# Where the norm of x is applied ahead of an input projection, and the order of turns and products there

### What does this kernel compute?

```python
def rms_norm(x, g):
    y = x * rsqrt(mean(x * x, axis=-1) + RMS_EPS)
    return y * g

hn = rms_norm(h, norm_mix_g)          # (1024, 1024)
proj = hn @ w_in                      # (1024, 1024) @ (1024, 2560)
q, k, v, su, sv = split(proj, 512 columns each)
# then: norm and rotation of q and k, differential attention, spatial gating of gelu(su), gelu(sv),
# output projection, residual, second norm, 32 experts with routing, residual
```

### What was edited?

The gain `norm_mix_g` is loaded as a column per part of the inner dimension and multiplied into w_in in the two splits. The projection takes raw x, so `xs` and its scaling are gone; the inverse root is a scale of ScalarE's evacuation of each result. The squares run on ScalarE during the steps 0 to 3. Turns come in pairs, and after each pair one token tile's products of the first four steps follow. The splits of steps 0 to 3 and the loads of their weights come earlier, between tiles of x; the gates' matrix `wsm` is loaded and masked ahead of the small loads, and the gain's load is issued by ScalarE.

```diff
...
@@ -367,9 +367,12 @@
                  (router[:, :, 0:NG], router_group_w[0].rearrange("(k p) n -> p k n", p=P)),
                  (router[:, :, NG:], router_expert_w[0].rearrange("(k p) n -> p k n", p=P)),
                  (gcol[:, :], norm_ffn_g.rearrange("l (k p) -> p (l k)", p=P)),
-                 (wsm[:, :, :], sgu_w[0].rearrange("g t s -> t g s")),
                  (bs[:, :], sgu_b[0].rearrange("g t -> t g")),
                  (posi[:, :], positions[0].rearrange("(t p) -> p t", p=P))]
+
+        def early_weights(t):
+
+            return {0: (0, 1), 1: (2,), 2: (3,)}.get(t, ())
 
         def done_groups(u):
 
@@ -449,16 +452,23 @@
 
         @block.sync
         def _(sp):
-            sp.dma_start(gmix[:, :], norm_mix_g.broadcast_to([P, D])).then_inc(gmix_in, 16)
+            def load_w(s):
+
+                sp.dma_start(w_raw[:, s % RAW, :], w_slice(s)).then_inc(w_in_sem[s % RAW], 16)
+
             for t in range(T):
                 sp.dma_start(xin[:, t, :], x_t[t]).then_inc(x_in[t], 16)
-            for s in range(STEPS):
+                if t < RING // 2:
+                    load_w(2 * t)
+                    load_w(2 * t + 1)
+            sp.dma_start(wsm[:, :, :], sgu_w[0].rearrange("g t s -> t g s")).then_inc(ws_in, 16)
+            for s in range(RING, STEPS):
                 if s == RAW:
                     for dst, src in SMALL:
                         sp.dma_start(dst, src, allow_slow_non_contiguous=True).then_inc(small_in, 16)
                 if s >= RAW:
                     sp.wait_ge(w_lo_done, s - RAW + 1)
-                sp.dma_start(w_raw[:, s % RAW, :], w_slice(s)).then_inc(w_in_sem[s % RAW], 16)
+                load_w(s)
 
             sp.wait_ge(w_used, STEPS)
             sp.dma_start(wo_raw[:, :, :], w_out[0].rearrange("(k p) n -> p k n", p=P)).then_inc(wo_in, 16)
@@ -538,13 +548,13 @@
                 link(pool.tensor_scalar(dst, src, 1.0 / n, EPS, ALU.mult, ALU.add))
                 return pool.tensor_tensor(dst, dst, half[:, 0:dst.shape[1]], ALU.pow)
 
+            pool.wait_ge(ws_in, 16)
+            pool.affine_select(out=wsm[:, :, :], in_=wsm[:, :, :], compare_op=ALU.is_ge, fill=0.0, base=0,
+                               pattern=[[0, G], [-1, P]], channel_multiplier=1).then_inc(ws_masked, 1)
             for t in range(T):
                 pool.wait_ge(ss_ready, t + 1)
                 rstd(rs[:, t:t + 1], ss[:, t:t + 1], D).then_inc(rs_ready, 1)
             pool.wait_ge(small_in, 16 * len(SMALL))
-
-            pool.affine_select(out=wsm[:, :, :], in_=wsm[:, :, :], compare_op=ALU.is_ge, fill=0.0, base=0,
-                               pattern=[[0, G], [-1, P]], channel_multiplier=1).then_inc(ws_masked, 1)
 
             pool.tensor_scalar(gq[:, :], gq[:, :], DH ** -0.5, None, ALU.mult).then_inc(consts_done, 1)
             pool.tensor_scalar(gatt[:, :], gatt[:, :], 1.0 - LAMBDA_INIT, None, ALU.mult).then_inc(consts_done, 1)
@@ -718,11 +728,13 @@
 
         @block.scalar
         def _(act):
+            act.dma_start(gmix[:, :], norm_mix_g.rearrange("l (k p) -> p (l k)", p=P),
+                          allow_slow_non_contiguous=True).then_inc(gmix_in, 16)
+
             def copy(dst, src):
                 return nc.scalar.activation(dst, src, ACT.Copy)
 
             def square_x(t):
-                act.wait_ge(x_in[t], 16)
                 if t:
                     act.wait_ge(ss_ready, t)
                 nc.scalar.activation(sq1[:, :], xin[:, t, :], ACT.Square,
@@ -732,20 +744,16 @@
                 act.wait_ge(w_in_sem[s % RAW], 16 * (s // RAW + 1))
                 if s >= RING:
                     act.wait_ge(w_used, s - RING + 1)
-                copy(w_hi[:, s % RING, :], w_raw[:, s % RAW, :]).then_inc(w_hi_done, 1)
-
-
-            for t in range(3):
-                square_x(t)
+                nc.scalar.activation(w_hi[:, s % RING, :], w_raw[:, s % RAW, :], ACT.Copy,
+                                     scale=gmix[:, s % KD:s % KD + 1]).then_inc(w_hi_done, 1)
+
+            act.wait_ge(gmix_in, 16)
             for t in range(T):
-                if t + 3 < T:
-                    square_x(t + 3)
+                for s in early_weights(t):
+                    split_w(s)
                 act.wait_ge(x_turned, t + 1)
                 copy(hn_hi[:, :, P * t:P * t + P], PS[2 + t % 2][:, :].rearrange("p (k n) -> p k n", n=P))\
                     .then_inc(hn_hi_done, 1)
-                if EARLY - 1 <= t <= EARLY:
-                    for s in range(RING // 2):
-                        split_w(RING // 2 * (t - EARLY + 1) + s)
 
             act.wait_ge(rope_arg, 2)
             nc.scalar.activation(sn[:, :, :], ang[:, 2], ACT.Sin).then_inc(sin_done, 1)
@@ -761,14 +769,19 @@
                     else:
                         act.wait_ge(w_used, KD * (j + 1))
                     dst = {SV: sv, SU: su, Q: q, K: k, V: v}[j]
-                    nc.scalar.activation(dst[:, t, :], bank(t), ACT.Gelu if j in (SV, SU) else ACT.Copy)\
-                        .then_inc(acc_out, 1)
+                    nc.scalar.activation(dst[:, t, :], bank(t), ACT.Gelu if j in (SV, SU) else ACT.Copy,
+                                         scale=rs[:, t:t + 1]).then_inc(acc_out, 1)
 
             for s in range(STEPS):
                 if s % KD == KD - 1:
+                    if s < KD:
+                        act.wait_ge(rs_ready, T)
                     evacuate(s // KD)
                 if s + RING < STEPS:
                     split_w(s + RING)
+                if s < T // 2:
+                    square_x(2 * s)
+                    square_x(2 * s + 1)
 
             for t in range(T):
                 act.wait_ge(qk_turned, t + 1)
@@ -1023,13 +1036,6 @@
 
             dve.wait_ge(gmix_in, 16)
 
-            def scale_x(t):
-                dve.wait_ge(rs_ready, t + 1)
-                if t >= 2:
-                    dve.wait_ge(x_turned, t - 1)
-                dve.scalar_tensor_tensor(out=xs[:, t % 2, :], in0=xin[:, t, :], scalar=rs[:, t:t + 1],
-                                         in1=gmix[:, :], op0=ALU.mult, op1=ALU.mult).then_inc(xs_ready, 1)
-
             def lower(dst, turned, hi, t):
 
                 return dve.tensor_tensor(dst[:, :, P * t:P * t + P],
@@ -1038,18 +1044,15 @@
 
             def split_w(s):
                 dve.wait_ge(w_hi_done, s + 1)
-                dve.tensor_tensor(w_lo[:, s % RING, :], w_raw[:, s % RAW, :], w_hi[:, s % RING, :].bitcast(F32),
-                                  ALU.subtract).then_inc(w_lo_done, 1)
-
-            scale_x(0)
+                dve.scalar_tensor_tensor(out=w_lo[:, s % RING, :], in0=w_raw[:, s % RAW, :],
+                                         scalar=gmix[:, s % KD:s % KD + 1], in1=w_hi[:, s % RING, :].bitcast(F32),
+                                         op0=ALU.mult, op1=ALU.subtract).then_inc(w_lo_done, 1)
+
             for t in range(T):
-                if t + 1 < T:
-                    scale_x(t + 1)
+                for s in early_weights(t):
+                    split_w(s)
                 dve.wait_ge(hn_hi_done, t + 1)
                 lower(hn_lo, PS[2 + t % 2][:, :], hn_hi, t).then_inc(hn_lo_done, 1)
-                if EARLY - 1 <= t <= EARLY:
-                    for s in range(RING // 2):
-                        split_w(RING // 2 * (t - EARLY + 1) + s)
 
 
             dve.wait_ge(ws_turned, 1)
@@ -1451,14 +1454,15 @@
 
 
             for t in range(T):
-                pe.wait_ge(xs_ready, t + 1)
+                pe.wait_ge(x_in[t], 16)
                 if t >= 2:
                     pe.wait_ge(hn_lo_done, t - 1)
-                turn(PS[2 + t % 2][:, :], xs[:, t % 2, :]).then_inc(x_turned, 1)
-                if t >= EARLY:
+                turn(PS[2 + t % 2][:, :], xin[:, t, :]).then_inc(x_turned, 1)
+                if t % 2:
+                    pe.wait_ge(hn_lo_done, t // 2 + 1)
                     for s in range(RING):
                         pe.wait_ge(w_lo_done, s + 1)
-                        project(s, t - EARLY)
+                        project(s, t // 2)
             pe.wait_ge(ws_masked, 1)
             pe.wait_ge(hn_lo_done, T)
             for g in range(G):
```

More of the change, by code:

```diff
@@ L113, in build @@
         at_gmix = at_const[0]
-        gmix = const("gmix", [P, D], F32)
+        at_const[0] += 4 * KB
         gffn = const("gffn", [P, D], F32)
@@ L129, in build @@
         gcol = const("gcol", [P, KD], F32)
+        gmix = const("gmix", [P, KD], F32)
         posi = const("posi", [P, T], I32)
@@ L172, in build @@
         xin = place("xin", [P, T, D], F32, B + 40 * KB)
-        xs = place("xs", [P, 2, D], F32, B + 16 * KB)
         sq1 = place("sq1", [P, D], F32, B + 24 * KB)
@@ L284, in build @@
         dve_step, pool_step = sem("dve_step"), sem("pool_step")
-        ws_out = sem("ws_out")
+        ws_in, ws_out = sem("ws_in"), sem("ws_out")
         made, sin_done, lam_exp, ws_masked, ws_turned, rope_arg, lam_dot = (
```

(4 more changed lines are left out.)

### What did one profiled run look like?

One profiled execution on the slowest core, in us unless ns is written; L12 is line 12 of the kernel. 1 busy time (PEld: TensorE's weight loads), 2 busy tenths in 40 slices (PEclk: granted clock), 3 DMA queues, 4 the chain that ended last, 5 costly groups with the idle time before them and its releaser, 6 DMA issues.

```text
span 1219.5 us, 15203 instructions
## 1 busy us (share of the span) xinstructions
PE 1095.0 (90%) x5344; PEld 897.0 (74%) x5345; DVE 825.3 (68%) x798; ACT 667.2 (55%) x804; POOL 365.5 (30%) x450
## 2 busy tenths in 40 slices
PE   5999999979996999972899999999999999999940
PEld 3888888846884768862688888888888888888830
DVE  5413136664666543459489889888998998988826
ACT  5222122043675443223377878777787878887720
POOL 4028129940175434102022222122122212122210
PEclk7999999995998999985899999999999999999975
DMA  8211110030000010142799999999999999999729
GB/s 281 80 52 51 45 52 9 1 138 17 19 20 34 19 35 22 66 180 101 263 353 378 387 391 380 394 408 380 405 401 380 385 380 387 372 368 365 282 95 396
DMA packets 67612, 267.38 MB, mean 219 GB/s; under 512 B 16112, under 2 KB 16752, under 8 KB 50672
## 3 DMA queue, kind: packets, MB, share of 16 engines
q1 hardware_dynamic: 56624, 245.82, 52.6%
q0 software_dynamic: 9792, 16.80, 3.7%
q10 hardware_dynamic: 1152, 4.19, 0.8%
HBM read 259.96 MB, written 25.69 MB: 234 GB/s over the span
## 4 chain that ended last, share of the span: by engine, by line
PE 80%; DVE 7%; POOL 6%; ACT 3%; DMA 2%; issue 2%; POOLq 0%; SPq 0%; ACTq 0%; DVEq 0%
PE ps L1564 12%; PE ps L1566 12%; PE ps L1565 12%; PE ps L1730 10%; PE ps L1438 7%; PE ps L1735 5%; PE ps L1529 4%; PE ps L1448 4%; PE ps L1450 4%; PE ps L1449 4%; PE ps L1559 2%; POOL rp L577 2%; POOL inv L539 2%; PE ps L1661 1%; DVE ew_lo L1357 1%
## 5 line engine op out<-in xcount | busy, mean ns | idle before, releaser
L722 ACT ACTIVATE ew_hi<-ew_raw 128x2048 fp32r<-128x2048 f32 x198 | 374.6, 1914 | 82.7 <-DMA ew_raw<-in_expert_w_up 47.7
L1357 DVE TENSOR_TENSOR ew_lo<-ew_raw,ew_hi 128x2048 fp32r<-128x2048 f32 x132 | 296.5, 2289 | 33.7 <-ACT ew_hi L722 33.0
L1564 PE MATMUL ps<-ew_hi,xT_hi 128*128 128x512 f32 x528 | 210.6, 399 | 8.4 <-DVE ew_lo L1357 4.8
L1566 PE MATMUL ps<-ew_hi,xT_lo 128*128 128x512 f32 x528 | 207.2, 392 | 0.0
L1565 PE MATMUL ps<-ew_lo,xT_hi 128*128 128x512 f32 x528 | 206.9, 392 | 0.0
L1364 DVE TENSOR_TENSOR ew_lo<-ew_raw,ew_hi 128x2048 fp32r<-128x2048 f32 x66 | 149.7, 2290 | 19.8 <-ACT ew_hi L722 19.4
L661 POOL COPY idx<-slots 128x1 int32 (+1 forms) x33 | 42.5, 1287 | 294.3 <-ACT y L722 294.3
L1448 PE MATMUL ps<-w_hi,hn_lo 128*128 128x512 f32 x320 | 126.4, 395 | 1.2 <-DVE w_lo L1041 1.2
L1450 PE MATMUL ps<-w_hi,hn_hi 128*128 128x512 f32 x320 | 125.5, 392 | 0.0
L1449 PE MATMUL ps<-w_lo,hn_hi 128*128 128x512 f32 x320 | 125.5, 392 | 0.0
L1564 PEld LDWEIGHTS ps<-ew_hi,xT_hi 128*128 128x128 f32 x528 | 100.1, 190 | 28.8 <-issue 5.0
(11 more groups left out here) (256 smaller groups left out, 1869.1 us busy)
## 6 DMA issues: line engine op xcount, KB each, us to landing
ew_raw<-in_expert_w_gate SPq DMA_DIRECT2D x66, 1024.0 KB, 7.8
ew_raw<-in_expert_w_up SPq DMA_DIRECT2D x66, 1024.0 KB, 8.8
ew_raw<-in_expert_w_down SPq DMA_DIRECT2D x66, 1024.0 KB, 7.4
w_raw<-in_w_in SPq DMA_DIRECT2D x40, 256.0 KB, 2.7
yin<-expert_rows SPq DMA_DIRECT2D x8, 1024.0 KB, 12.4
xin<-in_x SPq DMA_DIRECT2D x8, 512.0 KB, 8.2
wo_raw<-in_w_out SPq DMA_DIRECT2D x1, 4096.0 KB, 13.0
h<-in_x SPq DMA_DIRECT2D x8, 512.0 KB, 3.3
```

Of the source, the lines that this page charges most:

```text
L722: return nc.scalar.activation(dst, src, ACT.Copy)
L1357: dve.tensor_tensor(ew_lo[:, c, :], ew_raw[:, c, :], ew_hi[:, c, :].bitcast(F32), ALU.subtract)\
L1564: pe.matmul(dst, hi, w_hi, start=first, stop=False)
L1566: return pe.matmul(dst, lo, w_hi, start=False, stop=last)
```

### What were the times without the change?

| what | value |
|---|---|
| time, median of 3 runs | 1219.97 us (1219.88 to 1221.63) |
| profiled execution, its own time | 1221.19 us |
| span of its profile | 1219.5 us |
| busy: TensorE, VectorE, ScalarE, GpSimd | 1095.0, 825.3, 667.2, 365.5 us |
| chain that ended last, by engine | TensorE 80%, VectorE 7%, GpSimd 6%, ScalarE 3% |
| first square of x starts | 6.62 us |
| first turn of x, first product | 10.34 us, 23.11 us |
| TensorE busy at 0-10, 10-20, 20-30, 30-40, 40-50 us | 0.00, 6.81, 8.40, 10.00, 10.00 us |
| granted TensorE clock there | 1.00, 0.89, 0.50, 0.93, 1.00 |

### Faster or slower?

The edit hardly moved the run time (+0.43%).

The changed kernel took 1224.03 us, median of 11 runs (1222.63 to 1231.68), against 1219.97 us for the kernel before (11 runs, 1217.21 to 1225.22). The ratio is 1.0043, 95% interval 1.0022 to 1.0064: it is slower by about 0.4%. The profiled execution took 1223.49 us, its span is 1221.8 us, 2.3 us more than the span before.

The account below looks back on a forecast made before the run. TensorE was taken to set the time, held back by the chain ahead of its products; 33 us plus 48 products gave step 4 at 44 us instead of 52.5, 8.5 us earlier, hence 1211.5 us, range 1208.5 to 1215.5.

Parts of the forecast that it names:

- The early start: Head of the projection: first turn near 6.5 us, first products near 13, step 4 at 44 us, 8.5 us earlier.
- The second bound: Ahead of step 4: small loads, then VectorE's angles, put its weight split's end at about 42.6 us, capping gain near 10.
- the strongest way to a slower kernel: Projection's evacuations slow to 1.05 us each, TensorE waits 11.8 us in all, time 1223 us; chance of slower 0.03.
- All that follows moves with it: After the projection: attention and experts hang on its end and move with it, so the 8.5 us gain carries through.

### Why was the prediction wrong?

The prediction was 1211.5 us, faster, with a range of 1208.5 to 1215.5; the kernel took 1224.03, against 1219.97 before, and is slower.

**The main cause.** VectorE's split of step 4 waited 12.82 us for GpSimd's scaling of `gatt`, which the change had put, without touching it, behind the squares; TensorE stood still 12.91 us, 40.9 to 53.79, and had a lower clock after it. It had finished the first four steps at 40.9 us instead of 52.6, 11.7 us sooner, and lost 12.91 us in the pause and 2.57 us by the lower clock, 15.5 us. With the scaling of the two gains moved ahead of the inverse roots, and nothing else, the kernel took 1211.4 us, 12.6 us less.

**The early start: right, and larger than said.** The prediction had the first turn of x at 6.5 us, the first product at 13 and the products of token tiles 4 to 7 at 33; they came at 4.59, 11.18 and 29.74, the last 11.9 us sooner than before. Part of what exceeds the prediction is the rate: it took the whole first group of 12 products and the two turns after it at the lower clock, and ended them at 21.3 us. In the trace the products come at 0.43 us only up to 14.76, the quick rate starts there, and these turns are done by 17.4.

**The second bound: the step that failed.** The prediction said that the small loads and VectorE's angles "put that split's end at about 42.6 us, just ahead of TensorE, and cap the gain near 10 us". It took the chain into the split of step 4 as loads, angles, split. A third input stands there, the wait for `gq` and `gatt`. Its code stood in the kernel before; in the trace before it had no idle time, as VectorE arrived at about 49.6 us and the gains were ready at 36.2, so the waits did not name it. The prediction also said that squares may run between the splits because ScalarE idles 4.8 us a step there. ScalarE had the time, but GpSimd's queue behind them was not followed: roots of all eight tiles, then the gains. With the gains scaled ahead of the roots the split ended at 41.06 us, so the bound from loads and angles (42.6) was about right; in the changed kernel it ended near 53.7. The Trainium skill, page "Perfetto Trace Analysis", section "Tensor Engine Instruction (MATMUL, LD_WEIGHTS)", says that ScalarE, VectorE and GpSimd are "strict FIFO"; the traces agree, as the small loads were in at about 33 us and GpSimd, whose program has the roots first, took `gq` up at 52.00, right after the last root.

**The clock after the pause: left out.** After 12.91 us without work TensorE had 12 products at the lower level (0.43 us each) and lost 2.57 us. After a pause of 6.53 us, with four of the eight squares moved ahead of ScalarE's sines, it had them too. After 0.30 us, with the gains scaled first, or 0.94 us, with all eight squares ahead of the sines, it had none. The Trainium skill, page "TensorE: Matmul & The Clock Gate", section "What's actually happening", says that the throttled state is the default one and that activity releases it; these four pauses agree.

**The evacuations, the strongest way to a slower kernel: no cost here.** The prediction gave as the strongest way to a slower kernel that an evacuation, multiplied by its column of factors, would take 1.05 us, and TensorE would wait for it at each change of columns. Before, then changed:

```profile
L764 ACT ACTIVATE su<-ps 128x512 f32<-128x512 f32 x8 | 4.8, 598 | 0.6
L772 ACT ACTIVATE su<-ps,rs 128x512 f32<-128x512 f32 x8 | 5.4, 689 | 0.0
```

One took 689 ns instead of 598, far from 1.05 us and about the 0.68 us that TensorE needs for a tile. From the first evacuation of sv to that of su it took 42.20 us before (71.12 to 113.32) and 42.11 after (75.02 to 117.13). The upper split of the weights went from 629 to 721 ns in the profile's rows. The Trainium skill, page "ScalarE: Activation LUTs", section "What ACT_TABLE_LOAD costs", gives about 93 ns for each column operand of an ACTIVATE; these rows show 91 and 92 ns.

**"All that follows moves with it": only in part.** After the projection the changed kernel lost 3.90 us at the first evacuation and ended 2.3 us late; with the gains scaled first 15.15 us came back at that point and 12.2 us of span at the end. The difference lies in attention: that kernel was 16.36 us ahead of the changed one at the first score (262.34 against 278.70) and 11.14 us ahead where attention ends (527.32 against 538.46). The windows from the first score to the first load of the experts, with the columns as above, the clock third from the end, of before:

```profile
274.74:536.57 261.83, 245.12 (x1407) 197.61 (x1407) 134.97 (x224) 119.04 (x346) 90.27 (x92) 0.93 0.09 31
```

of the changed kernel:

```profile
278.70:538.46 259.76, 244.21 (x1407) 196.84 (x1407) 134.98 (x224) 119.05 (x346) 90.24 (x92) 0.94 0.09 31
```

and of the one with the gains scaled first:

```profile
262.34:527.32 264.98, 249.61 (x1407) 201.21 (x1407) 135.00 (x224) 118.96 (x346) 90.11 (x92) 0.92 0.08 31
```

The instructions are the same 1407, VectorE and ScalarE are busy for the same time, but the stretch takes 259.76 to 264.98 us and with the gains scaled first TensorE is busy 5.4 us longer than in the changed kernel, at a lower clock. The clock differs most in a stretch of 50 us that begins 90 us after the first score, of the changed kernel:

```profile
368.70:418.70 50.00, 39.17 (x252) 29.87 (x252) 31.81 (x52) 27.42 (x87) 26.49 (x21) 0.97 0.10 33
```

and of the one with the gains scaled first:

```profile
352.34:402.34 50.00, 39.81 (x222) 30.34 (x221) 28.88 (x45) 25.15 (x80) 26.46 (x21) 0.83 0.09 33
```

TensorE did 30 fewer matmuls there, at 0.83 of the clock instead of 0.97. With all eight squares ahead of the sines the profile has the long attention as well (265.09 us), with four of them there it doesn't (259.68). Each of these is one profile, and the times of one kernel spread by as much from run to run (1217.21 to 1225.22 us before). So it is not shown whether the longer attention belongs to a kernel or to that execution, nor why the clock was lower in it.

**Near the predicted number with one order changed: partly luck.** With the gains scaled first the kernel took 1211.4 us, and 1211.5 had been predicted. But step 4 began 11.49 us sooner than before (41.11 against 52.60) where 8.5 had been predicted, and in its profile attention took 3.15 us longer than before (264.98 against 261.83). The early start was larger than said, and not all of it reached the end.

### What carries over to other kernels?

Before an engine's work is moved, follow each wait that stands between the moved work and the bottleneck through the queues of all engines, those too that have no idle time in the trace: a wait that was met long ago costs nothing there and becomes the bound when what feeds it moves behind something else. Put a wait at the first instruction that reads the data, and small set-up work ahead of a loop that waits for others; of these two only the second was tried here. A gain at the head of a kernel need not reach its end one for one: here 15.15 us at the first evacuation were 12.2 us at the end, in profiles whose attention stages ran at different granted clocks.

### What did the runs show of the hardware that was not expected?

The runs of one kernel spread: 1217.21 to 1225.22 us before, 1222.63 to 1231.68 in the changed kernel, 1207.67 to 1216.2 with all squares ahead of the sines. By and large the mean granted clock goes along with it: in the changed kernel's eleven runs the longest two (1231.68 and 1230.9 us) had 0.935, the five shortest 0.942 to 0.945, and with all squares ahead of the sines the two shortest (1207.67 and 1210.04 us) had 0.949 and 0.950, the other four 0.941 to 0.943. A difference of one run is therefore no measure of a change of 0.4% here; in the single profiles the changed kernel is 2.3 us behind, in the medians 4.1.

The granted clock that the windows give was not borne out by the products at the head of the kernel: it reads 1.00 from 10 to 20 us, while the products came at 0.43 us up to 14.76, the rate that they had again at 53.79 to 59.08, where it reads lower (0.54 over 50 to 60 us). There the rate is better read from the distance of the starts.
